# A home of its own, modulo 512 bytes, for each of seven weight slots

## The chip, the cores and the metric

The kernel runs on one core of a Trainium2 chip. The metric is device time in microseconds (us) of one execution, the median over several runs. Before the change it is 1622.57 us (three runs, 1621.14 to 1626.47).

## The reference, cut to what matters

Three transformer layers on one sequence of 256 tokens and width 1024, all in float32: a layer with dilated window attention, a gated linear attention layer, and a layer that joins attention over a context with a gated delta rule. Each ends in a gated feed-forward block. What matters here is the many products with weight matrices:

```
qkv = h @ a_w_in                                  # 1024 x 9216
g, u = split(rms_norm(h) @ ffn_w_gate_up)         # 1024 x 5632, two layers
h = h + (silu(g) * u) @ ffn_w_down                # 2816 x 1024
...
p = modulate(rms_norm_2(x), sh1, sc1) @ w_in      # third layer
x = x + g2 * conv_ffn(modulate(rms_norm_2(x), sh2, sc2), w_up, conv_w, conv_b, w_down)
```

## The kernel before, in words

**Weights in halves.** Every weight matrix is cut into chunks of 512 columns and 1024 rows, and each chunk into two *halves* of 4 x 128 rows by 512 columns (HK = 4, CW = 512), so that a half is 2048 float32 in each of 128 partitions, 8192 bytes. The halves are numbered in the order of their use by `Weights.add`. SyncE loads half h into raw slot h % 4 (`load`, L179 ff.) as soon as the half four places before it has been used. ScalarE copies it, rounded, into high slot h % 3 (`hi`, L191). VectorE writes the rest, raw minus high, into the low slot (`lo`, L218). A low slot lies on the same bytes as its raw slot: the subtraction works in place. So there are seven slots, four raw/low and three high.

**Three products for one.** `mm3` (L355 to L358) makes a product of float32 precision from three matmuls in the type float32r: stationary high with moving high (L356), stationary high with moving low (L357), stationary low with moving high (L358). Each matmul has its own weight load, so the same stationary block is loaded twice in a row and then its low part. In the profile's names of a matmul the first tensor behind the arrow is the moving one.

**Who moves and who stands.** Four helpers call `mm3`, and they differ in which side the slot is on:

- `chunk_tok` (L373), `last_tok` and the down projection (`down_pe`): the activations `xs` or `hid` stand (128 columns), the weight slot moves, 512 columns.
- `chunk_feat` (L388): the weight slot stands, `xs` moves, 256 columns, or 512 with `both`.
- `chunk_pairs` (L410), the up projections of the three feed-forward blocks (`ffn`): the weight slot stands, `xf` moves, 256 columns.
- `narrow`: small weights in `wzs` stand, `xs` moves.

**Order of the work.** One program order per engine is written out by hand, with semaphores between the engines. TensorE goes through the halves in order; ScalarE splits a half once the half three places before it is used, VectorE follows ScalarE, SyncE loads four ahead. The third layer's delta rule uses the slots as scratch memory while no weights are in them (`layer_c`, `slots`, L2928; `spare`, L305).

**Homes.** `build` places tensors by hand (L250 ff.). I call the start address of a tensor modulo 512 bytes its *home*. All rows inside the slots, `xs`, `xf` and `hid` that a matmul starts at are multiples of 512 bytes from the tensor's start, so a tensor's home is the home of every operand cut from it.

```
at[0] += (256 - at[0]) % 512
raw = place("raw", [P, NRAW, HK, CW])
wlo = nc.alloc_sbuf_tensor_at("wlo", [P, NRAW, HK, CW], F32R, offset=raw_at)
whi = place("whi", [P, NHI, HK, CW], F32R)
at[0] += -at[0] % 512
xs = place("xs", [P, 4, KT, SEQ], F32R)
xf = nc.alloc_sbuf_tensor_at("xf", [P, 2, KT, SEQ], F32R, offset=at[0] - 4 * 4 * KT * SEQ - 64)
```

So all seven slots have the home 256, `xs` and `hid` (and the `wzs` of the third layer) the home 0, and `xf` the home 448. Between the last slot and `xs` 256 bytes are free.

Of the kernel before, what the change touches and what calls it, by code (L numbers as in the profile page):

```python
# [22 lines left out]
F32 = mybir.dt.float32  # L23
F32R = mybir.dt.float32r
I32 = mybir.dt.int32
ALU = mybir.AluOpType
ACT = mybir.ActivationFunctionType
AX = mybir.AxisListType

P = 128  # L30
# [5 lines left out]
CW = 512  # L36
HK = 4
# [111 lines left out]

NRAW, NHI = 4, 3  # L150


class Weights:

# [24 lines left out]
    def load(self, h):  # L179
        sp, s = self.nc.sync, h % NRAW  # L180
        if h >= NRAW:
            sp.wait_ge(self.used.sem, h - NRAW + 1)
        for (k0, k1, c0, c1), src in self.src[h]:
            self.raw_in[s].inc_dma(sp.dma_start(self.raw[:, s, k0:k1, c0:c1], src))

    def hi(self, h):
        act, nk = self.nc.scalar, self.nk[h]
        act.wait_ge(self.raw_in[h % NRAW].sem, self.in_at[h])
        if h >= NHI:
            act.wait_ge(self.used.sem, h - NHI + 1)  # L190
        self.hi_ok.inc(act.activation(self.whi[:, h % NHI, 0:nk, :], self.raw[:, h % NRAW, 0:nk, :], ACT.Copy))  # L191

    def hi_quarter(self, h, k):
        act = self.nc.scalar
        if k == 0:
            act.wait_ge(self.raw_in[h % NRAW].sem, self.in_at[h])
            if h >= NHI:
                act.wait_ge(self.used.sem, h - NHI + 1)
        i_ = act.activation(self.whi[:, h % NHI, k, :], self.raw[:, h % NRAW, k, :], ACT.Copy)
        (self.hi_ok if k == HK - 1 else self.hi_part).inc(i_)  # L200

    def lo_quarter(self, h, k, part):
        dve = self.nc.vector
        if k == 0:
            dve.wait_ge(self.raw_in[h % NRAW].sem, self.in_at[h])
        if k == HK - 1:
            dve.wait_ge(self.hi_ok.sem, h + 1)
        else:
            dve.wait_ge(self.hi_part.sem, part)
        i_ = dve.tensor_tensor(self.wlo[:, h % NRAW, k, :], self.raw[:, h % NRAW, k, :], self.whi[:, h % NHI, k, :].bitcast(F32), ALU.subtract)  # L210
        if k == HK - 1:
            self.lo_ok.inc(i_)

    def lo(self, h):
        dve, nk = self.nc.vector, self.nk[h]
        dve.wait_ge(self.raw_in[h % NRAW].sem, self.in_at[h])
        dve.wait_ge(self.hi_ok.sem, h + 1)
        self.lo_ok.inc(dve.tensor_tensor(self.wlo[:, h % NRAW, 0:nk, :], self.raw[:, h % NRAW, 0:nk, :],  # L218
                                         self.whi[:, h % NHI, 0:nk, :].bitcast(F32), ALU.subtract))

    def of(self, h):

        return self.whi[:, h % NHI], self.wlo[:, h % NRAW]

    def wait_pe(self, h):
        self.nc.tensor.wait_ge(self.hi_ok.sem, h + 1)
# [25 lines left out]
def build(nc, ins, out, const_at, vec_at, row_at):  # L252
    pe, act, dve, pool, sp = nc.tensor, nc.scalar, nc.vector, nc.gpsimd, nc.sync
# [7 lines left out]
    at = [nc.sbuf_base + (-nc.sbuf_base) % 64]  # L261

    def place(name, shape, dt=F32, offset=None):
        n = int(np.prod(shape[1:]))
        t = nc.alloc_sbuf_tensor_at(name, shape, dt, offset=at[0] if offset is None else offset)
        if offset is None:
            at[0] += 4 * (n + -n % 8)
        return t
# [16 lines left out]

    at[0] += (256 - at[0]) % 512
    raw_at = at[0]
    raw = place("raw", [P, NRAW, HK, CW])
    wlo = nc.alloc_sbuf_tensor_at("wlo", [P, NRAW, HK, CW], F32R, offset=raw_at)
    whi = place("whi", [P, NHI, HK, CW], F32R)  # L290
    at[0] += -at[0] % 512
    xs = place("xs", [P, 4, KT, SEQ], F32R)
    xf = nc.alloc_sbuf_tensor_at("xf", [P, 2, KT, SEQ], F32R, offset=at[0] - 4 * 4 * KT * SEQ - 64)
# [8 lines left out]
    XS = 4 * KT * SEQ  # L302
    wide = place("wide", [P, arena_n + XS], offset=arena_at - 4 * XS)

    spare = nc.alloc_sbuf_tensor_at("spare", [P, (NRAW + NHI) * HK * CW], F32, offset=raw_at)  # L305

    class Carve:


        def __init__(self, start=0, end=arena_n, of=None):  # L310
            self.at, self.end = start, end
            self.of, self.zero = (wide, XS) if of is None else (of, 0)
# [200 lines left out]
    def first_norm(scale, chunk):  # L513
# [35 lines left out]
        def on_pe():  # L549
# [6 lines left out]
            for _ in range(16):  # L556
                pe.matmul(ps[:, 0, 0:P], ident, ident, start=True, stop=True)

        return load, on_act, on_dve, on_pe

    tile_ok = Signal(nc, "pe", "last_tile")
# [863 lines left out]
    class GateWeights:  # L1425


        def __init__(self):
            w_in = ins["b_w_in"][0]
            c = Carve(start=B_EARLY + 2 * KT * 2 * GLA_RANK)  # L1430
            wz = c(KT, 2 * GLA_RANK)
            self.zT, self.wg, self.gain = c(SEQ), c(2, QK), c(VW)
            self.end, self.rows_at, at_ = c.at, rows_in.n + 16, Stage()
            load, self.hi, self.lo, self.product, self.out_at = narrow([(w_in[:, 2 * QK + 2 * VW:], 0)], wz, wzs[0], 7, SEQ)
            at_.meet(act)
            load()
            load_row(self.gain, "b_out_norm")
            at_.meet(dve)
            lb_zero.inc(dve.memset(self.wg[0:32], 0.0))
            act.wait_ge(lb_zero.sem, 1)  # L1440
            lb_w.inc_dma(act.dma_start(self.wg[0:GLA_RANK, 0, :], ins["b_w_gate_f"][0]))
            lb_w.inc_dma(act.dma_start(self.wg[GLA_RANK:32, 1, :], ins["b_w_gate_b"][0]))
# [1474 lines left out]
    def layer_c(akv, z_chunks, pa, pd, outs, qkv_chunks, nxt, norm):  # L2917
# [8 lines left out]
        HALF, first_z = HK * CW, z_chunks[0][0]  # L2926

        def slots(raw_=None, hi=None):  # L2928

            at = (first_z + raw_) % NRAW if hi is None else NRAW + (first_z + hi) % NHI  # L2930
            return Carve(at * HALF, (at + 1) * HALF, spare)

        K, PT = ([KP[j], slots(2 + j)(GDN_HEADS, TT, P)][::1 - 2 * j] for j in range(2))
        XN = [c(GDN_HEADS, TT, P), slots(hi=2)(GDN_HEADS, TT, P)]
        cols_ = [c(2, GDN_HEADS, NT2) for _ in range(6)] + [c(GDN_HEADS, NT2), c(GDN_HEADS, TT)]
        G = c(CW)
# [3 lines left out]
        masks = gdn.rearrange("p t n -> p (t n)")[:, 0:2 * len(LEVELS) * P].rearrange("p (m n) -> p m n", n=P)  # L2940
        first = gdn.rearrange("p t n -> p (t n)")[:, 3 * CW:]
        r1, r2 = slots(hi=0), slots(hi=1)
        ring = (r1(2, CW), slots(1)(4, CW), r1(2, CW))
        gdn_heads(qkv, G, cols_, masks, gdn, K, XN, XT, PT, first, slots(0), slots(0), ring, [r2(CW) for _ in range(2)], z_chunks[0])
# [298 lines left out]
```

## Time and profile before

| | us |
|---|---|
| median of three runs | 1622.57 |
| the profiled execution, its own time | 1620.72 |
| its span, first to last instruction | 1619.4 |
| TensorE busy | 1569.6 |
| VectorE busy | 1083.0 |
| ScalarE busy | 792.1 |
| GpSimd busy | 288.1 |

The profiled execution is 1.85 us under the median, and its span 1.3 us under its own time. Matmuls overlap in the profile: the duration of one is longer than the distance from its start to the start of the next. That distance, here called the *spacing*, is what a matmul adds to TensorE's time; it is read from the first and the last start of a row of matmuls and their number.

### The profile page before, as it was taken

The page shows a single profiled execution, that of the slowest core. Times are in us where ns is not written, and L with a number is a line of the kernel's source. Part 1 is how long each engine was busy: PE and PEld are TensorE (multiplying, and loading weights), DVE is VectorE, ACT ScalarE, POOL GpSimd, SP SyncE. Part 2 cuts the span into 40 slices and gives each one's busy share as a digit, 9 for nine tenths or more (in the row PEclk, how much of TensorE's full clock was granted, in tenths as well). Part 3 has the DMA queues.
Part 4 walks back from the last instruction along what each step waited for, and adds up shares of the span by engine and source line. Part 5 has one row for each costly group of instructions (what it writes and reads, how often), then busy time and mean ns, then how long its engine had stood idle before and what let it go on. Part 6 is the DMA issues. An engine that isn't in the chain of part 4 may idle for free. (4 is left out here: it accounts for less than half of the span.)

```text
span 1619.4 us, 24724 instructions
## 1 busy us (share of the span) xinstructions
PE 1569.6 (97%) x9994; PEld 1387.5 (86%) x9994; DVE 1083.0 (67%) x1490; ACT 792.1 (49%) x1012; POOL 288.1 (18%) x247
## 2 busy tenths in 40 slices
PE   8999999999999999999999999988998999999997
PEld 7878878889998886899988878768998988889986
DVE  5868666578887566677556765356667655678854
ACT  5446565454433473544444464375433654356642
POOL 4654260000010000000001600006576000000000
PEclk9999999999999999999999999999999999999999
DMA  7553332177787351677544413100000354556543
GB/s 263 204 184 131 129 130 79 53 256 245 245 285 260 131 182 52 214 269 260 175 171 139 157 30 115 42 18 4 1 2 14 120 196 172 178 170 194 197 169 117
DMA packets 155392, 240.94 MB, mean 149 GB/s; under 512 B 12272, under 2 KB 80624, under 8 KB 155152
## 3 DMA queue, kind: packets, MB, share of 16 engines
q1 hardware_dynamic: 141632, 208.69, 38.3%
q0 software_dynamic: 6816, 27.08, 4.4%
q10 hardware_dynamic: 6832, 3.59, 0.8%
q8 instruction: 80, 1.31, 0.3%
q14 instruction: 32, 0.26, 0.1%
HBM read 238.29 MB, written 1.05 MB: 148 GB/s over the span
## 5 line engine op out<-in xcount | busy, mean ns | idle before, releaser
L218 DVE TENSOR_TENSOR wlo<-raw,whi 128x2048 fp32r<-128x2048 f32 x198 | 454.2, 2308 | 158.9 <-ACT whi L191 158.9
L191 ACT ACTIVATE whi<-raw 128x2048 fp32r<-128x2048 f32 x198 | 372.7, 1887 | 244.0 <-PE ps L358 170.2
L356 PE MATMUL ps<-xf,whi 128*128 128x256 f32 x1056 | 294.5, 279 | 3.9 <-DVE wlo L218 1.8
L358 PE MATMUL ps<-xf,wlo 128*128 128x256 f32 x1056 | 293.4, 278 | 0.0
L357 PE MATMUL ps<-xf,whi 128*128 128x256 f32 x1056 | 293.4, 278 | 0.0
L356 PE MATMUL ps<-whi,xs 128*128 128x512 f32 x672 | 267.4, 398 | 1.7 <-DVE wlo L218 0.7
L358 PE MATMUL ps<-whi,xs 128*128 128x512 f32 x672 | 262.2, 390 | 0.0
L357 PE MATMUL ps<-wlo,xs 128*128 128x512 f32 x672 | 261.7, 389 | 0.0
L356 PEld LDWEIGHTS ps<-xf,whi 128*128 128x128 f32 x1056 | 198.2, 188 | 6.7 <-issue 6.6
L357 PEld LDWEIGHTS ps<-xf,whi 128*128 128x128 f32 x1056 | 199.2, 189 | 0.0
L358 PEld LDWEIGHTS ps<-xf,wlo 128*128 128x128 f32 x1056 | 198.9, 188 | 0.0
L356 PEld LDWEIGHTS ps<-whi,xs 128*128 128x128 f32 x672 | 126.3, 188 | 28.0 <-issue 3.2
L358 PEld LDWEIGHTS ps<-whi,xs 128*128 128x128 f32 x672 | 126.1, 188 | 26.9
L357 PEld LDWEIGHTS ps<-wlo,xs 128*128 128x128 f32 x672 | 126.4, 188 | 24.3
L356 PE MATMUL ps<-whi,hid 128*128 128x512 f32 x264 | 103.4, 392 | 1.5 <-DVE wlo L218 1.5
L358 PE MATMUL ps<-whi,hid 128*128 128x512 f32 x264 | 102.8, 389 | 0.0
L357 PE MATMUL ps<-wlo,hid 128*128 128x512 f32 x264 | 102.8, 389 | 0.0
L1056 POOL TENSOR_TENSOR wide<-wide 128x512 f32<-128x512 f32 (+1 forms) x30 | 71.7, 2411 | 103.5 <-DVE wide L1043 99.0
L356 PE MATMUL ps<-xs,whi 128*128 128x256 f32 (+1 forms) x256 | 87.2, 341 | 1.9 <-DVE wlo L218 1.0
L950 DVE SCALAR_TENSOR_TENSOR wide<-wide,small 128x512 f32<-128x512 f32 x112 | 84.2, 751 | 5.7 <-DMA wide<-in_w_mod 1.7
L357 PE MATMUL ps<-xs,whi 128*128 128x256 f32 (+1 forms) x256 | 86.0, 336 | 0.0
L358 PE MATMUL ps<-xs,wlo 128*128 128x256 f32 (+1 forms) x256 | 86.0, 336 | 0.0
(381 smaller groups left out, 2495.5 us busy)
## 6 DMA issues: line engine op xcount, KB each, us to landing
raw<-in_ffn_w_gate_up SPq DMA_DIRECT2D x88, 512.0 KB, 4.7
raw<-in_a_w_in SPq DMA_DIRECT2D x72, 512.0 KB, 4.4
raw<-in_w_in SPq DMA_DIRECT2D x60, 512.0 KB, 4.3
wide<-in_w_mod POOLq DMA_DIRECT2D x24, 1024.0 KB, 7.4
raw<-in_w_up SPq DMA_DIRECT2D x44, 512.0 KB, 4.5
raw<-in_ffn_w_down SPq DMA_DIRECT2D x40, 512.0 KB, 4.6
raw<-in_b_w_in SPq DMA_DIRECT2D x24, 512.0 KB, 4.5
raw<-in_w_down SPq DMA_DIRECT2D x20, 512.0 KB, 4.0
```

Source lines behind the costliest of these rows:

```text
L191: self.hi_ok.inc(act.activation(self.whi[:, h % NHI, 0:nk, :], self.raw[:, h % NRAW, 0:nk, :], ACT.Copy))
L218: self.lo_ok.inc(dve.tensor_tensor(self.wlo[:, h % NRAW, 0:nk, :], self.raw[:, h % NRAW, 0:nk, :], self.whi[:, h % NHI, 0:nk, :].bitcast(F ...
L356: pe.matmul(o, ahi, bhi, start=start, stop=False)
L357: pe.matmul(o, ahi, blo, start=False, stop=False)
L358: return pe.matmul(o, alo, bhi, start=False, stop=stop)
L950: i_ = dve.scalar_tensor_tensor(a, self.half[:, s, k], by, a, ALU.mult, ALU.add)
L1056: i_ = pool.tensor_tensor(self.av[:, t], self.xv[:, t], bc(cos[:, t, :], 1, self.nh), ALU.mult)
```

## The change

Each slot becomes a tensor of its own. Raw and low slots 0 to 3 go to the homes 256, 320, 384 and 384, the three high slots to 448. The 256 free bytes are spent on it: three steps of 64 between slots, 64 behind the last. `xs`, `xf` and all that is placed behind them keep their addresses, and so does raw slot 0. No instruction is added or taken out; operands change their addresses. The scratch tensors of the delta rule move along with their slots.

```
+RAW_BELOW, HI_BELOW = (256, 192, 128, 128), (64, 64, 64)
...
-            self.raw_in[s].inc_dma(sp.dma_start(self.raw[:, s, k0:k1, c0:c1], src))
+            self.raw_in[s].inc_dma(sp.dma_start(self.raw[s][:, k0:k1, c0:c1], src))
...
-        self.hi_ok.inc(act.activation(self.whi[:, h % NHI, 0:nk, :], self.raw[:, h % NRAW, 0:nk, :], ACT.Copy))
+        self.hi_ok.inc(act.activation(self.whi[h % NHI][:, 0:nk, :], self.raw[h % NRAW][:, 0:nk, :], ACT.Copy))
...
-        return self.whi[:, h % NHI], self.wlo[:, h % NRAW]
+        return self.whi[h % NHI], self.wlo[h % NRAW]
...
-    raw = place("raw", [P, NRAW, HK, CW])
-    wlo = nc.alloc_sbuf_tensor_at("wlo", [P, NRAW, HK, CW], F32R, offset=raw_at)
-    whi = place("whi", [P, NHI, HK, CW], F32R)
+    slot_at = []
+
+    def slot_home(below):
+
+        at[0] += (512 - below - at[0]) % 512
+        slot_at.append(at[0])
+        return at[0]
+
+    raw, wlo, whi = [], [], []
+    for j, below in enumerate(RAW_BELOW):
+        raw.append(nc.alloc_sbuf_tensor_at(f"raw{j}", [P, HK, CW], F32, offset=slot_home(below))[:, :, :])
+        wlo.append(nc.alloc_sbuf_tensor_at(f"wlo{j}", [P, HK, CW], F32R, offset=at[0])[:, :, :])
+        at[0] += 4 * HK * CW
+    for j, below in enumerate(HI_BELOW):
+        whi.append(nc.alloc_sbuf_tensor_at(f"whi{j}", [P, HK, CW], F32R, offset=slot_home(below))[:, :, :])
+        at[0] += 4 * HK * CW
...
-            at = (first_z + raw_) % NRAW if hi is None else NRAW + (first_z + hi) % NHI
-            return Carve(at * HALF, (at + 1) * HALF, spare)
+            n = (first_z + raw_) % NRAW if hi is None else NRAW + (first_z + hi) % NHI
+            start = (slot_at[n] - raw_at) // 4
+            return Carve(start, start + HALF, spare)
```

## Rows read from the trace of the kernel before

**Rows 1.** The page: busy time of each engine, and the granted clock in 40 slices.
```profile
PE 1569.6 (97%) x9994; PEld 1387.5 (86%) x9994; DVE 1083.0 (67%) x1490; ACT 792.1 (49%) x1012; POOL 288.1 (18%) x247
PEclk9999999999999999999999999999999999999999
```

**Rows 2.** Waits of TensorE: who waited for whom, us in total, times, longest.
```profile
PE ps L552 <- DMA vec<-in_vecs: 6.5, 1, 6.5
PE ps L356 <- DVE wlo L218: 5.0, 7, 1.6
PE ps L2418 <- ACT wide L2608: 4.8, 3, 2.5
```

**Rows 3.** Groups by shape: count, busy us, mean ns, idle before and releasers.
```profile
L218 DVE TENSOR_TENSOR wlo<-raw,whi 128x2048 fp32r<-128x2048 f32 x192 | 447.1, 2342 | 151.7 <-ACT whi L191 151.7
L191 ACT ACTIVATE whi<-raw 128x2048 fp32r<-128x2048 f32 x192 | 366.4, 1913 | 224.3 <-PE ps L358 150.6 <-DMA raw<-in_ffn_w_gate_up 26.3 <-DMA raw<-in_ffn_w_down 24.9
L356 PE MATMUL ps<-xf,whi 128*128 128x256 f32 x1056 | 294.5, 279 | 3.9 <-DVE wlo L218 1.8 <-DVE xf L506 1.0 <-DVE xf L497 1.0
L356 PE MATMUL ps<-whi,xs 128*128 128x512 f32 x672 | 267.4, 398 | 1.7 <-DVE wlo L218 0.7 <-DVE xs L506 0.6 <-DVE xs L497 0.2
L356 PE MATMUL ps<-whi,hid 128*128 128x512 f32 x264 | 103.4, 392 | 1.5 <-DVE wlo L218 1.5
L356 PE MATMUL ps<-xs,whi 128*128 128x512 f32 x128 | 49.9, 390 | 0.9 <-issue 0.9
L356 PE MATMUL ps<-xs,whi 128*128 128x256 f32 x128 | 37.3, 292 | 1.0 <-DVE wlo L218 1.0
```

**Rows 4.** Timeline of TensorE in the third up projection: start us, us; 174 starts apart.
```profile
1439.94 0.28 PE L356 MATMUL ps<-xf,whi 128*128 128x256 f32 x1
...
1459.66 0.28 PE L356 MATMUL ps<-xf,whi 128*128 128x256 f32 x1
```

**Rows 5.** Timeline of TensorE in the second up projection: 168 starts apart.
```profile
689.88 0.28 PE L358 MATMUL ps<-xf,wlo 128*128 128x256 f32 x1
...
709.67 0.28 PE L358 MATMUL ps<-xf,wlo 128*128 128x256 f32 x1
```

**Rows 6.** Instructions on xf by up projection: duration ns min/median/max, first and last start.
```profile
L357 PE MATMUL ps<-xf,whi x352: 276/276/283, 334.7 to 462.4; 128*128 128x256 f32 x176
...
L357 PE MATMUL ps<-xf,whi x338: 278/281/281, 678.8 to 801.5; 128*128 128x256 f32 x169
...
L357 PE MATMUL ps<-xf,whi x352: 276/276/279, 1429.9 to 1549.2; 128*128 128x256 f32 x176
```

**Rows 7.** Timeline of TensorE, slot standing and xs moving, 256 columns: 78 starts apart.
```profile
541.46 0.28 PE L358 MATMUL ps<-xs,wlo 128*128 128x256 f32 x1
...
550.82 0.28 PE L358 MATMUL ps<-xs,wlo 128*128 128x256 f32 x1
```

**Rows 8.** Timeline of TensorE, slot moving, 512 columns: 174 starts apart.
```profile
19.99 0.39 PE L358 MATMUL ps<-whi,xs 128*128 128x512 f32 x1
...
59.43 0.39 PE L358 MATMUL ps<-whi,xs 128*128 128x512 f32 x1
```

**Rows 9.** Groups by shape from 1042 to 1047 us: wzs at home 0 standing, xs moving.
```profile
L356 PE MATMUL ps<-xs,wzs 128*128 128x512 f32 x8 | 3.1, 389 | 0.0
```

**Rows 10.** Timeline of TensorE behind a break, slot moving, 512 columns: 9 starts apart.
```profile
122.88 0.40 PE L357 MATMUL ps<-wlo,xs 128*128 128x512 f32 x1
...
124.97 0.39 PE L357 MATMUL ps<-wlo,xs 128*128 128x512 f32 x1
```

**Rows 11.** Instructions on g_halves, whose stationary operand is one column repeated (L2468): ns min/median/max.
```profile
L2468 PE MATMUL ps<-g_halves,g_pick x16: 276/283/365, 1235.0 to 1244.4; 128*128 128x256 f32 x16
```

**Rows 12.** Groups by shape: matmuls of the delta rule in plain float32, on scratch and elsewhere.
```profile
L2523 PE MATMUL ps<-spare 128*128 128x128 f32 x384 | 51.5, 278 | 0.0
L1203 PE MATMUL ps<-wide 128*128 128x128 f32 x256 | 34.4, 277 | 0.5 <-ACT wide L1314 0.2
```

**Rows 13.** DMA issues: count, KB each, median us from issue to landing.
```profile
raw<-in_ffn_w_gate_up SPq DMA_DIRECT2D x88, 512.0 KB, 4.7
raw<-in_w_down SPq DMA_DIRECT2D x20, 512.0 KB, 4.0
```

More of the change, by code:

```diff
@@ L198, in hi_quarter @@
                 act.wait_ge(self.used.sem, h - NHI + 1)
-        i_ = act.activation(self.whi[:, h % NHI, k, :], self.raw[:, h % NRAW, k, :], ACT.Copy)
+        i_ = act.activation(self.whi[h % NHI][:, k, :], self.raw[h % NRAW][:, k, :], ACT.Copy)
         (self.hi_ok if k == HK - 1 else self.hi_part).inc(i_)
@@ L209, in lo_quarter @@
             dve.wait_ge(self.hi_part.sem, part)
-        i_ = dve.tensor_tensor(self.wlo[:, h % NRAW, k, :], self.raw[:, h % NRAW, k, :], self.whi[:, h % NHI, k, :].bitcast(F32), ALU.subtract)
+        i_ = dve.tensor_tensor(self.wlo[h % NRAW][:, k, :], self.raw[h % NRAW][:, k, :], self.whi[h % NHI][:, k, :].bitcast(F32), ALU.subtract)
         if k == HK - 1:
@@ L217, in lo @@
         dve.wait_ge(self.hi_ok.sem, h + 1)
-        self.lo_ok.inc(dve.tensor_tensor(self.wlo[:, h % NRAW, 0:nk, :], self.raw[:, h % NRAW, 0:nk, :],
-                                         self.whi[:, h % NHI, 0:nk, :].bitcast(F32), ALU.subtract))
+        self.lo_ok.inc(dve.tensor_tensor(self.wlo[h % NRAW][:, 0:nk, :], self.raw[h % NRAW][:, 0:nk, :],
+                                         self.whi[h % NHI][:, 0:nk, :].bitcast(F32), ALU.subtract))
     def of(self, h):
-        return self.whi[:, h % NHI], self.wlo[:, h % NRAW]
+        return self.whi[h % NHI], self.wlo[h % NRAW]
     def wait_pe(self, h):
@@ L287, in build @@
     raw_at = at[0]
-    raw = place("raw", [P, NRAW, HK, CW])
-    wlo = nc.alloc_sbuf_tensor_at("wlo", [P, NRAW, HK, CW], F32R, offset=raw_at)
-    whi = place("whi", [P, NHI, HK, CW], F32R)
+    slot_at = []
[11 more added lines that the diff above has]
+        at[0] += 4 * HK * CW
+    raw_at = slot_at[0]
+    spare_n = (at[0] - raw_at) // 4
     at[0] += -at[0] % 512
@@ L303, in build @@
     wide = place("wide", [P, arena_n + XS], offset=arena_at - 4 * XS)
-    spare = nc.alloc_sbuf_tensor_at("spare", [P, (NRAW + NHI) * HK * CW], F32, offset=raw_at)
+    spare = nc.alloc_sbuf_tensor_at("spare", [P, spare_n], F32, offset=raw_at)
     class Carve:
```

## The prediction

> **What bounds the kernel now.** I read the page first: TensorE is busy for 97% of the span and at its full clock in every slice [rows 1], so the time is TensorE's. The list of its waits comes next [rows 2]: the longest is the first load of constants, 6.5 us, and all its waits for a low half together are 5.0 us in 7 waits. So neither the splitting on ScalarE and VectorE nor the loads end last anywhere; the sum of the spacings does. The groups by shape give the counts [rows 3]. `mm3` issues three matmuls for each L356, so there are 3 x 1056 = 3168 with xf (256 columns), 3 x (672 + 264) = 2808 with the slot moving (512 columns), 3 x 128 = 384 with xs moving and 512 columns, and 384 with 256 columns.
>
> Then the timelines, for the spacing. In the third up projection 174 starts take 19.72 us, 113.3 ns each [rows 4]; in the second, 168 take 19.79 us, 117.8 ns each [rows 5]; with xs moving and 256 columns 78 take 9.36 us, 120.0 ns each [rows 7]; with the slot moving and 512 columns 174 take 39.44 us, 226.7 ns each [rows 8]. The reader should see that equal work has three spacings. The durations follow them, 163 ns longer each time: 276, 281, 283 and 389 ns. That lets me date the states: 276 is the median of the first and of the third up projection, 281 of the second [rows 6].
>
> **What the change moves.** No instruction comes or goes; addresses move by 64, 128 or 192 bytes. I write the distance of two operands as home of the moving one minus home of the standing one, modulo 512.
> - Slot moving over xs or hid (2808 matmuls): 256 before; afterwards 448 for high, and 256, 320, 384, 384 for low.
> - Slot standing, xs moving (768): 256 before; afterwards 64 for high, and 256, 192, 128, 128 for low.
> - Slot standing, xf moving (3168): 192 before; afterwards 0 for high (two of three matmuls), and 192, 128, 64, 64 for low.
>
> **TensorE, term by term.** If the distance decided the spacing, 192 would be read from rows 4 to 6 and 256 from rows 7 and 8. But at the one distance 192 there are two spacings, 113.3 and 117.8, the one the rule in two blocks, the other all through the second [rows 6]. And where one column is repeated as the standing operand and the moving operand always starts at the same address (L2468), a single place shows durations of 276 and of 283 within 16 matmuls [rows 11]. So a stretch falls into one of several beats with all homes equal, and what chooses is how it starts. With 512 columns, distance 256 [rows 8] and distance 0 [rows 9] give the same 389 ns, that is 226.7 ns apart; I cost this group at nothing. For the 3168 matmuls on xf the bounds are the known beats. All at 113.3: the second block gains 1056 x 4.5 ns = 4.7 us. All at 120.0: two blocks lose 2112 x 6.7 = 14.1 us and one 1056 x 2.2 = 2.3 us, 16.4 us in sum. I take the present mixture, one block in three in the slower beat, since equal homes made it: 0, and keep -4.7 and +16.4. For the 384 with xs and 256 columns the bounds are 0 and 384 x 6.7 = -2.6 us; I take 0, as rows 7 show only one beat there.
>
> The Trainium skill, TensorE: Matmul & The Clock Gate, section on the back-to-back issue gap, puts a warm matmul at its columns over 2.4 GHz plus about 2.5 ns, 215.8 ns for 512 columns; the trace has 226.7. By that gap 3192 matmuls would have 35 us to give back, if the homes were what holds them up. The skill's page SBUF — State Buffer, section on who interferes with whom, gives TensorE two independent read ports, one for the moving operand and one for the weight load; by it a home changes nothing and the sum is zero. No row here shows the ports themselves.
>
> **The other engines.** The subtraction reads raw and high and writes on raw: 2342 ns in the mean, the copy 1913 ns [rows 3]. If other homes made either slower or faster, the path would see it through the waits for a low half, 5.0 us in all [rows 2]: a gain is at most that, and a loss of 100 ns in each split would show in those 7 waits alone, 0.7 us. What hides it: a half is 48 matmuls, 5.4 us on xf at 113.3 ns, and copy and subtraction together take 4.3 us, on two engines. I take 0. The loads keep their number and size. Loads of 512 KB land in 4.0 to 4.7 us [rows 13]; were each 0.7 us later, the cover is three halves, 16.3 us on xf, against 4.7 + 4.3 us. If that cover were gone, each late half would cost up to 0.7 us. I take 0. The delta rule's matmuls take 278 ns on scratch in the slots and 277 ns elsewhere [rows 12], so a shifted scratch is worth 384 x 1 ns at most, 0.4 us either way; 0.
>
> **The sum** is 0 against the profiled execution's own 1620.72 us, which lies 1.85 us under the median of the runs; I write 1621.
>
> **Rivals.** What a measurement of this kernel can tell from no change is about 0.3%, 4.9 us.
>
> *Slower, the high slots now share xf's home.* Place: the three up projections. If the distance does decide and 0 is as bad with 256 columns as 256 is [rows 7], two of three matmuls go to 120.0 and the third stays at 113.3, 117.8 in the mean: 2112 x 4.5 = 9.4 us more in the first and third block, nothing in the second, 2.6 us back from xs. That gives 1627.5; if the low ones go along, 1637.1. It decides from the point at which more than half of the first and third block have a duration above 276. For it: 120.0 is the only beat at distance 256 in rows 7, and the only stretches at 113.3 are at other distances. Against it: rows 6 and 11. A second, smaller way: high and low slots at different distances keep the 512-column stretches from settling. Behind a break 9 starts take 2.09 us, 232.2 ns each [rows 10], before they come to 226.7. Should that stay, 2808 x 5.5 = 15.4 us, 1636.
>
> *Faster, every stretch finds the short beat.* If the 117.8 and the 120.0 come from high and low parts at one home, both go to 113.3: -4.7 - 2.6 = -7.3 us, 1613.4. For it: the short beat exists at 192 and is the rule there. Against it: only a few low halves keep 192. A larger one: the 512 columns give up the same step of 6.7 ns, 2808 x 6.7 = 18.8 us, 1602; against it are the equal 389 ns of rows 8 and 9.
>
> *The change does not reach the path.* That the slots did not move is excluded by the diff; that a home is nothing to TensorE ends where the forecast does.
>
> **How the numbers follow.** No measurable change 0.37, at 1621, own range 1616 to 1625.5. Slower 0.32: 0.25 for the shared home at 1627.5 and up, 0.07 for the unsettled stretches. Faster 0.31: 0.26 at 1613.4 or a part of it, 0.05 for the 512 columns. Both signs together hold more than the forecast, so the range is wide: 1612 takes in the short beat everywhere with 1.4 us to spare, 1637 the shared home with the low slots along. Left out are 1602 and sums of both slower ways, with some 0.05 at each end, and less than 0.1 for what no case names.
>
> **What would show it.** Right: durations on xf still 276 in most blocks and 281 in some; 283 with xs; 389 with 512 columns; means near 2342 and 1913 ns on VectorE and ScalarE; the same waits of TensorE. The slower rival shows as 281 to 283 in all three blocks, or as 395 instead of 389 with 512 columns; the faster one as 276 in the second block and with xs. The forecast is wrong if a block's beat follows the homes: every stretch with one slot pair in one beat, with another in another, whatever it started from.

## The result, and the profile after

The changed kernel takes 1637.11 us in the median of four runs (1636.66 to 1637.91), the kernel before 1621.86 us beside it (1620.54 to 1626.47): a ratio of 1.0092, 95% interval [1.0077, 1.0107]. It is slower, by 0.9%. The profiled execution took 1636.66 us with a span of 1635.4 us, 15.9 us more than before.

The page of the changed kernel, busy time of each engine and granted clock, answers to [rows 1]:

```profile
PE 1588.8 (97%) x9994; PEld 1395.4 (85%) x9994; DVE 1083.5 (66%) x1490; ACT 793.2 (49%) x1012; POOL 288.1 (18%) x247
...
PEclk9999999999999999999999999999999999999999
```

As many instructions as before on every engine, VectorE and ScalarE within 1.1 us, TensorE 19.2 us busier, with a granted clock of 0.998 in the mean in both traces, the upper of its two levels. So the loss is TensorE's own. The list of waits, against [rows 2] (line numbers are 17 higher in this part of the code, 2 higher in the splitting):

```profile
PE ps L373 <- DVE wlo L220: 2.7, 5, 0.8
```

TensorE waits 2.3 us less for low halves than the 5.0 us of [rows 2]: it has become slower, and the splitting has not. That is in the groups by shape, against [rows 3] and [rows 12] (count, busy us, mean ns, idle before):

```profile
L220 DVE TENSOR_TENSOR wlo<-raw,whi 128x2048 fp32r<-128x2048 f32 x192 | 447.2, 2341 | 155.8 <-ACT whi L193 155.7
...
L2540 PE MATMUL ps<-spare 128*128 128x128 f32 x384 | 50.7, 275 | 0.0
```

2341 ns for 2342, 275 ns for 278. Loads of 512 KB land in 3.7 to 4.8 us, in the median of each group, where the trace before has 3.7 to 4.7 ([rows 13] show two of its groups, at 4.7 and 4.0). Then the instructions on xf by up projection, against [rows 6] (ns min/median/max, first and last start):

```profile
L374 PE MATMUL ps<-xf,whi x352: 277/281/285, 336.8 to 467.5; 128*128 128x256 f32 x176
...
L374 PE MATMUL ps<-xf,whi x352: 277/281/285, 679.8 to 807.7; 128*128 128x256 f32 x176
...
L374 PE MATMUL ps<-xf,whi x352: 277/281/285, 1439.9 to 1564.3; 128*128 128x256 f32 x176
```

All three blocks have a median of 281 ns now; before, two of three had 276. The first lasts 130.7 us from first to last start where it lasted 127.7, the third 124.4 where it lasted 119.3; the second lasts 127.9 us, where it lasted 127.6 (673.9 to 801.5).

Last the timeline of TensorE, in the order of time, each stretch by its first and last start: slot moving with 512 columns over a long stretch (171 starts), inside it a half in raw slot 0 (18 starts) and one in slot 2 (18), then xs moving with 256 columns (24) and with 512 (150), then xf moving with 256 columns in the third up projection (168):

```profile
19.95 0.40 PE L375 MATMUL ps<-whi,xs 128*128 128x512 f32 x1
...
39.52 0.40 PE L373 MATMUL ps<-whi,xs 128*128 128x512 f32 x1
...
43.74 0.40 PE L373 MATMUL ps<-whi,xs 128*128 128x512 f32 x1
...
50.68 0.39 PE L373 MATMUL ps<-whi,xs 128*128 128x512 f32 x1
...
54.80 0.39 PE L373 MATMUL ps<-whi,xs 128*128 128x512 f32 x1
...
59.37 0.39 PE L375 MATMUL ps<-whi,xs 128*128 128x512 f32 x1
...
547.91 0.28 PE L375 MATMUL ps<-xs,wlo 128*128 128x256 f32 x1
...
550.69 0.28 PE L375 MATMUL ps<-xs,wlo 128*128 128x256 f32 x1
...
1000.05 0.39 PE L375 MATMUL ps<-xs,wlo 128*128 128x512 f32 x1
...
1034.61 0.39 PE L375 MATMUL ps<-xs,wlo 128*128 128x512 f32 x1
...
1499.86 0.28 PE L375 MATMUL ps<-xf,wlo 128*128 128x256 f32 x1
...
1519.72 0.28 PE L375 MATMUL ps<-xf,wlo 128*128 128x256 f32 x1
```

Divide each stretch by its starts. Slot moving: 39.42 us / 171 = 230.5 ns, where [rows 8] have 226.7; the half in slot 0 has 234.4, that in slot 2 228.9. xs: 115.8 ns with 256 columns ([rows 7]: 120.0) and 230.4 with 512. xf: 118.2 ns, where [rows 4] have 113.3.

To see what that makes over the whole run I added up all distances from one start to the next in the two traces. A distance within 25 ns of the shortest known beat (113.3 or 226.7 ns) counts as a spacing, a longer one as a break, with what it has above that beat:

| group | matmuls | mean spacing before | after | us more |
|---|---|---|---|---|
| xf moving, 256 columns | 3168 | 115.0 | 118.1 | +9.9 |
| slot moving, 512 columns | 2808 | 227.4 | 231.3 | +10.6 |
| xs moving, 256 columns | 384 | 119.8 | 116.5 | -1.2 |
| xs moving, 512 columns | 384 | 226.8 | 230.9 | +1.6 |
| breaks in these groups | | | | -3.9 |
| the rest of TensorE's time | | | | -1.0 |

The sum is +16.0, against 15.9 in the span. It has to close, since these are all the distances from TensorE's first start to its last; what the table shows is where the loss is, and that the rest of TensorE's time changed by only 1.0 us. Two thirds of TensorE's matmuls carry it, half of it where the slot stands and half where it moves. Of the 3.9 us by which the breaks are shorter, 2.3 are the shorter waits for low halves above.

### The profile page after: what moved, and what is told of

Read it like the earlier page. It is cut to its first block and busy times, and to the rows that moved or that the text cites. A ratio compares the mean times of both kernels' runs of the same rounds, so it can differ in the third digit from the quotient of the medians.

```text
span 1635.4 us, 24724 instructions
## 1 busy us (share of the span) xinstructions
PE 1588.8 (97%) x9994; PEld 1395.4 (85%) x9994; DVE 1083.5 (66%) x1490; ACT 793.2 (49%) x1012; POOL 288.1 (18%) x247
```

## The experiments

Three theories went in. *Distance* (D): the spacing follows from the homes of the two operands, moving minus standing, modulo 512. *Start* (S), the prediction's: a stretch has one of several beats with homes equal, and how it starts chooses. *Mixed homes* (M): it is the difference of high and low slots that keeps stretches from settling. All kernels compute the whole of the reference. Diffs are against the changed kernel; where all homes are 256 the addresses are those of the kernel before.

**e1: raw and low slots back to 256, high slots alone at 448**

```diff
-RAW_BELOW, HI_BELOW = (256, 192, 128, 128), (64, 64, 64)
+RAW_BELOW, HI_BELOW = (256, 256, 256, 256), (64, 64, 64)
```

> Raw and low slots back at 256, only the high slots at 448. Theory D (the distance of homes sets the spacing): on xf two of three matmuls are at distance 0 and slow, so the mean on xf stays near 117.8 ns, and the time stays within 4 us of the changed kernel's 1637. Theory M (different homes of high and low keep a stretch from settling, whatever the distances): 512 columns stay near 231 ns instead of 226.7, xf near 118, again near 1637. Theory S (my forecast, the start chooses): back at 1622.

Measured: 1642.41 us (1642.32 to 1644.07), ratio 1.0125 [1.0096, 1.0154]. Its timeline, slot moving (168 starts), then xf (168 starts):

```profile
19.92 0.40 PE L373 MATMUL ps<-whi,xs 128*128 128x512 f32 x1
...
59.31 0.40 PE L373 MATMUL ps<-whi,xs 128*128 128x512 f32 x1
...
1499.92 0.28 PE L373 MATMUL ps<-xf,whi 128*128 128x256 f32 x1
...
1519.71 0.28 PE L373 MATMUL ps<-xf,whi 128*128 128x256 f32 x1
```

117.8 ns on xf and 234.5 ns with the slot moving. The high slots alone lose more than the whole change; the raw homes that go with them there give 5.3 us back. No theory had that: D and M said some 1637, S 1622.

**e2: the other part alone, high slots at 256, raw and low slots as in the change**

```diff
-RAW_BELOW, HI_BELOW = (256, 192, 128, 128), (64, 64, 64)
+RAW_BELOW, HI_BELOW = (256, 192, 128, 128), (256, 256, 256)
...
     raw, wlo, whi = [], [], []
+    for j, below in enumerate(HI_BELOW):
+        whi.append(nc.alloc_sbuf_tensor_at(f"whi{j}", [P, HK, CW], F32R, offset=slot_home(below))[:, :, :])
+        at[0] += 4 * HK * CW
```

(The high slots are placed first, so that the free bytes suffice.)

> High slots back at 256, raw and low slots at 256, 320, 384, 384 as in the change. Theory D: two of three matmuls on xf keep distance 192, so 113.3 ns with raw slot 0 and at most a third of the loss elsewhere, some 1625 to 1629. Theory M: only the halves of raw slot 0 settle (226.7 and 113.3 ns), three quarters do not, some 1633. Theory S: 1622.

Measured: 1628.55 us (1627.16 to 1629.77), 1.0043 [1.0031, 1.0056]. Slot moving (171 starts), then xf (174 starts):

```profile
19.86 0.39 PE L374 MATMUL ps<-whi,xs 128*128 128x512 f32 x1
...
59.46 0.40 PE L374 MATMUL ps<-whi,xs 128*128 128x512 f32 x1
...
1499.86 0.28 PE L376 MATMUL ps<-xf,wlo 128*128 128x256 f32 x1
...
1519.75 0.28 PE L376 MATMUL ps<-xf,wlo 128*128 128x256 f32 x1
```

231.6 and 114.3 ns. The total came as the distance theory had it, but for another reason: the loss is in the 512 columns, not on xf. By slot the halves have 226.9, 231.1, 233.3 and 233.3 ns with the slot moving (18 starts each). On xf they settle at 113.3 ns with slots 0, 2 and 3 (home 256 or 384), but for one half in slot 0 that has 117.8, and have 118.2 with slot 1 (home 320).

**e3: all seven slots at 448**

```diff
-RAW_BELOW, HI_BELOW = (256, 192, 128, 128), (64, 64, 64)
+RAW_BELOW, HI_BELOW = (64, 64, 64, 64), (64, 64, 64)
```

> All seven slots at 448, so high and low are at one home, and at distance 0 from xf. Theory D: all on xf at 120 ns, 16 us more than before, 1637 or so unless the 512 columns change. Theory M: everything settles, 226.7 ns with 512 columns and 113.3 or 117.8 ns on xf, 1618 to 1627. Theory S: 1622.

Measured: 1647.29 us (1645.76 to 1647.33), 1.015 [1.0125, 1.0174]. Slot moving (171 starts), then xf (165 starts):

```profile
19.87 0.40 PE L373 MATMUL ps<-whi,xs 128*128 128x512 f32 x1
...
59.78 0.39 PE L373 MATMUL ps<-whi,xs 128*128 128x512 f32 x1
...
1499.85 0.28 PE L373 MATMUL ps<-xf,whi 128*128 128x256 f32 x1
...
1519.65 0.28 PE L373 MATMUL ps<-xf,whi 128*128 128x256 f32 x1
```

Here all homes of slots are equal, and the stretches settle at 233.4 and 120.0 ns, not at 226.7 and 113.3. That ends the mixed-homes theory as the whole cause, and the start theory as far as distance 0 with 256 columns goes: every half of all three blocks has 120.0. The reader should compare the distances: 448 (192 above a whole 256) gives 233.4 with 512 columns, distance 0 gives 120.0 with 256.

**e7: the kernel before, with xf moved to home 0**

```diff
-RAW_BELOW, HI_BELOW = (256, 192, 128, 128), (64, 64, 64)
+RAW_BELOW, HI_BELOW = (256, 256, 256, 256), (256, 256, 256)
...
-    xf = nc.alloc_sbuf_tensor_at("xf", [P, 2, KT, SEQ], F32R, offset=at[0] - 4 * 4 * KT * SEQ - 64)
+    xf = nc.alloc_sbuf_tensor_at("xf", [P, 2, KT, SEQ], F32R, offset=at[0] - 4 * 4 * KT * SEQ - 0)
```

> The kernel before with xf's home moved from 448 to 0, the slots all at 256: distance 256 on xf instead of 192. Theory D: 120.0 ns on xf in all three blocks as with xs before, 3168 x 5.0 ns = 15.9 us more, 1637.5. Theory M and theory S: 113.3 or 117.8 ns, 1617 to 1627.

Measured: 1634.8 us (1633.35 to 1637.15), 1.0076 [1.0051, 1.0101]. xf (165 starts):

```profile
1499.93 0.28 PE L373 MATMUL ps<-xf,whi 128*128 128x256 f32 x1
...
1519.73 0.28 PE L373 MATMUL ps<-xf,whi 128*128 128x256 f32 x1
```

120.0 ns, in all three blocks, as the distance theory had it, and the slot moving stays at 226.7. No slot has moved and only 64 bytes of xf's home: the home of the other operand does the same. With e3 this makes the distance, not the slot's place, what the 120.0 hangs on (0 in one, 256 in the other).

**e4 and e5: all seven slots at 384, and at 320**

```diff
-RAW_BELOW, HI_BELOW = (256, 192, 128, 128), (64, 64, 64)
+RAW_BELOW, HI_BELOW = (128, 128, 128, 128), (128, 128, 128)
```

```diff
-RAW_BELOW, HI_BELOW = (256, 192, 128, 128), (64, 64, 64)
+RAW_BELOW, HI_BELOW = (192, 192, 192, 192), (192, 192, 192)
```

> All seven slots at 384. On xf the distance is 64: 113.3 or 117.8 ns by theory D. The slot moving over xs or hid is at distance 384: 226.7 ns if 512 columns like every even multiple of 64, and 233.3 as at 448 if only 0 and 256 are good; the first gives 1617 to 1626, the second 2808 x 6.6 ns = 18.5 us more. xs over a slot is at 128: 120.0 ns with 256 columns if even multiples are bad there.

> All seven slots at 320. On xf the distance is 128, an even multiple: 120.0 ns by theory D. The slot moving is at 320, an odd one: 233.3 ns. xs over a slot at 192: 113.3 or 117.8 ns with 256 columns. In sum near 1647, as with all at 448. If the odd and even rule is wrong and each distance has a value of its own, xf or the 512 columns come out otherwise.

Measured: e4 1638.78 us (1633.17 to 1639.76), 1.0094 [1.0067, 1.0121]; e5 1634.89 us in its one execution. e4, slot moving (171 starts):

```profile
20.03 0.39 PE L374 MATMUL ps<-wlo,xs 128*128 128x512 f32 x1
...
59.76 0.40 PE L374 MATMUL ps<-wlo,xs 128*128 128x512 f32 x1
```

e5, slot moving (174 starts), then xs moving with 512 columns (150), then xf (168):

```profile
20.01 0.39 PE L374 MATMUL ps<-wlo,xs 128*128 128x512 f32 x1
...
59.84 0.39 PE L374 MATMUL ps<-wlo,xs 128*128 128x512 f32 x1
...
999.96 0.40 PE L375 MATMUL ps<-xs,wlo 128*128 128x512 f32 x1
...
1034.96 0.40 PE L375 MATMUL ps<-xs,wlo 128*128 128x512 f32 x1
...
1499.90 0.28 PE L374 MATMUL ps<-xf,whi 128*128 128x256 f32 x1
...
1519.84 0.28 PE L374 MATMUL ps<-xf,whi 128*128 128x256 f32 x1
```

e4 has 232.3 ns with the slot moving (distance 384), and mostly 117.8 on xf (64). e5 has 228.9 (distance 320), 233.3 with xs moving (192) and 118.7 on xf (128). So both expectations fell, e4's as well, which had 226.7 or 233.3 for the slot moving: there are not two values, one for odd and one for even steps of 64, but others in between. And 233.3 at distance 192 here is the 233.4 of distance 448 in e3: with 512 columns the pattern has a period of 256 bytes.

**e6: high slots at 256, low slots at 448** (placed as in e2)

```diff
-RAW_BELOW, HI_BELOW = (256, 192, 128, 128), (64, 64, 64)
+RAW_BELOW, HI_BELOW = (64, 64, 64, 64), (256, 256, 256)
```

> High slots at 256, raw and low slots at 448. If each matmul has the spacing of its own distance, added up (theory D): xf (2 x 113.3 + 120.0) / 3 = 115.6 ns, 512 columns (2 x 226.7 + 233.3) / 3 = 228.9 ns, together 1.9 + 6.2 = 8 us over before, 1629. If high and low at different homes cost more than the sum (as 234.7 ns did with high at 448 and low at 256, where the sum is 231.1): 512 columns above 231, 1635 or more.

Measured: 1635.68 us (1635.0 to 1636.06), 1.0086 [1.0065, 1.0106]. xf (168 starts):

```profile
1499.90 0.28 PE L375 MATMUL ps<-xf,whi 128*128 128x256 f32 x1
...
1519.69 0.28 PE L375 MATMUL ps<-xf,whi 128*128 128x256 f32 x1
```

If the three matmuls of `mm3` each had their own distance's beat, xf would be at (2 x 113.3 + 120.0) / 3 = 115.6 ns and the slot moving at (2 x 226.7 + 233.4) / 3 = 228.9. The second is what the trace has (228.9, 174 starts in 39.83 us); on xf it is 117.8, 2.2 more, and 122.2 in some halves of the first block. With the slower beat of distance 192 in place of the faster, the mean of the three is (2 x 117.8 + 120.0) / 3 = 118.5, so 117.8 lies between the two sums and 122.2 above both. So mixed homes do cost something of their own in places: what is left of M. The total is as the expectation had it for such a cost, but it arose on xf and not, as expected, with 512 columns.

**e8 to e11: the kernel before with xf at 320, 480, 416 and 352** (the diff of e7 with -192, -32, -96 and -160 in place of -0; distances 64, 224, 160 and 96)

> The kernel before with xf's home moved from 448 to 320, the slots all at 256: distance 64 on xf instead of 192, all else as before. Theory D in the form that fits the first four runs (256 columns: 120.0 ns where the distance is an even multiple of 64, the short beat where it is an odd one): 113.3 ns in all three blocks if 64 lacks the slower beat of 117.8 that 192 has, 1617; the same mixture as before, 1617 to 1626, if it has it. If instead 192 alone is good and every other distance is bad: 120.0 ns, 1637.

> The kernel before with xf's home moved from 448 to 480: distance 224, half way between 192 (113.3 or 117.8 ns) and 256 (120.0). If the spacing follows the distance in steps finer than 64: a value of its own, perhaps one without the second beat, 1617 if it is 113.3 ns throughout. If only multiples of 64 count, it is as 192 or as 256: 1622 or 1635.

> The kernel before with xf's home at 416: distance 160, between 192 (113.3 or 117.8 ns) and 128 (118.7). In steps finer than 64 a value of its own, 1617 if it is 113.3 ns throughout; as 192, 1622; as 128, 1633.

> The kernel before with xf's home at 352: distance 96, between 64 (113.3 or 117.8 ns) and 128 (118.7). By a period of 256 and a likeness of 64 and 192, the mirror of 160; 1617 if 113.3 ns throughout, 1627 as at 64, 1633 as at 128.

Measured: e8 1627.25 us (1620.6 to 1634.07), 1.0034 [1.0019, 1.0049]; e9 1630.25 (1630.06 to 1631.27), 1.0058 [1.0037, 1.0079]; e10 1630.65 (1628.96 to 1632.21), 1.0061 [1.0042, 1.008]; e11 1634.75 (1632.98 to 1636.9), 1.0087 [1.0067, 1.0108]. e8, xf in the first up projection (168 starts) and in the second (177):

```profile
339.90 0.28 PE L374 MATMUL ps<-xf,whi 128*128 128x256 f32 x1
...
359.69 0.28 PE L374 MATMUL ps<-xf,whi 128*128 128x256 f32 x1
...
689.84 0.28 PE L374 MATMUL ps<-xf,whi 128*128 128x256 f32 x1
...
709.90 0.28 PE L374 MATMUL ps<-xf,whi 128*128 128x256 f32 x1
```

e11, xf in the third (165):

```profile
1499.95 0.28 PE L373 MATMUL ps<-xf,whi 128*128 128x256 f32 x1
...
1519.75 0.28 PE L373 MATMUL ps<-xf,whi 128*128 128x256 f32 x1
```

At distance 64 there are the two beats of distance 192, 117.8 and 113.3 ns, here with the slower one in the whole first block and in 14 of the second block's 22 halves. The profiled execution was the fastest of the twelve, which lie 13.5 us apart with all homes equal. If all of xf went from one beat to the other, that would be 3168 x 4.5 = 14.3 us (an estimate from the two beats); that the beats make this spread is not shown, as one execution was profiled. e11 has 120.0, e9 118.4 and e10 117.3 in the same place (171 starts in 20.24 and 20.06 us). But e10 has 120.0 in the first six halves of its first block (168 starts in 20.16 us) and 118.7 all through the second: three beats at one distance. The homes count in steps finer than 64 bytes, and none of the four brings a gain.

**e12: the kernel before, profiled once more**

Its source is that of the kernel before, with nothing edited; against the changed kernel the whole diff of the change is undone.

> The kernel before, unchanged, profiled a second time. If which of the two beats at distance 192 a stretch on xf falls into is left to how it starts, the blocks at 113.3 and at 117.8 ns are others than in the first profile (113.3, 117.8, 113.3), and the time goes in steps of some 4.7 us per block between 1616 and 1630. If homes alone decide, the same three blocks come back, and the spread of the runs has another cause.

Measured: 1620.1 us (1617.56 to 1624.88), 1.0001 [0.9986, 1.0016]. Instructions on xf by up projection:

```profile
L357 PE MATMUL ps<-xf,whi x352: 276/276/283, 335.1 to 462.8; 128*128 128x256 f32 x176
...
L357 PE MATMUL ps<-xf,whi x352: 276/281/282, 674.9 to 801.7; 128*128 128x256 f32 x176
...
L357 PE MATMUL ps<-xf,whi x352: 276/276/279, 1429.2 to 1548.6; 128*128 128x256 f32 x176
```

The medians 276, 281 and 276 of [rows 6] come again, in the same blocks. But 10 of the 66 halves are in the other beat: the first six of the first block have 117.8 ns now where they had 113.3, and the ninth to the twelfth of the second have 113.3 where they had 117.8. Here are 168 starts each: in the second block of e12 before a break and behind it, then the stretch behind the same break in the first profile:

```profile
699.90 0.28 PE L356 MATMUL ps<-xf,whi 128*128 128x256 f32 x1
...
719.69 0.28 PE L356 MATMUL ps<-xf,whi 128*128 128x256 f32 x1
...
721.96 0.28 PE L356 MATMUL ps<-xf,whi 128*128 128x256 f32 x1
...
741.00 0.28 PE L356 MATMUL ps<-xf,whi 128*128 128x256 f32 x1
```

```profile
720.93 0.28 PE L356 MATMUL ps<-xf,whi 128*128 128x256 f32 x1
...
740.72 0.28 PE L356 MATMUL ps<-xf,whi 128*128 128x256 f32 x1
```

117.8, 113.3 and 117.8 ns, all at the same addresses. The beat changes behind a break of 0.9 us, in which TensorE does eight small matmuls (L968). So it is in all five traces with several beats at one distance and all slots at one home (the kernel before, e4, e8, e10, e12): between two breaks a stretch on xf keeps one beat. At the distances 64, 160 and 192, then, the start theory holds in part: the distance says which beats there are, and which of them a stretch takes is settled where it starts. What decides it there is not shown; most stretches came back in the same beat, so it is hardly plain chance.

What all runs give together, spacing in ns by distance, from stretches with all slots at one home:

| distance (moving - standing) | 0 | 64 | 96 | 128 | 160 | 192 | 224 | 256 |
|---|---|---|---|---|---|---|---|---|
| 256 columns | 120.0 | 113.3 / 117.8 | 120.0 | 118.7 | 117.3 / 118.7 / 120.0 | 113.3 / 117.8 | 118.4 | 120.0 |
| 512 columns | 226.7 | 228.9 | | 232.4 | | 233.3 | | 226.7 |

(0, 64, 128 and 192 with 512 columns also hold the values of 256, 320, 384 and 448.) Where one distance was reached from two pairs of homes, the values agree: distance 128 with 256 columns has 118.7 with xf over slots at 320 (e5) and 118.8 with xs over slots at 384 (e4). The table comes near the changed kernel too. With each matmul at its own distance and the four raw slots in equal parts it gives 232.3 ns with the slot moving and, by the beat of 64 and 192, 118.2 to 119.3 on xf; the trace has 231.3 and 118.1. It says too why no kernel here beats the one before: its 2808 + 384 matmuls with 512 columns are at the best distance, and its 3168 on xf at one of the two best of the eight tried.

## Why the prediction was wrong

The forecast was no measurable change at 1621 us, with 0.37; the sign was wrong, and 1637.11 lies 0.1 us above the range's upper end. Point by point:

- **What bounds the kernel: held.** The loss is in TensorE's spacings; all else of its time changed by -3.9 (breaks) and -1.0 us.
- **The 512 columns, costed at nothing: the first step that failed.** The prediction put it so: "With 512 columns, distance 256 [rows 8] and distance 0 [rows 9] give the same 389 ns, that is 226.7 ns apart; I cost this group at nothing." The two points lie one period apart (e3, e5), so they had to be equal, and a flat line through them missed everything between: 228.9, 232.4 and 233.3 ns. The change moved all slots but raw slot 0 off the two good distances. Cost: +10.6 us with the slot moving, +1.6 with xs. The term also lacked a bound of its own in the sum; the nearest row of the trace with another spacing at 512 columns, [rows 10] at 232.2, stood only with a rival.
- **xf, "what chooses is how it starts", present mixture, 0: the second step that failed.** It was drawn from [rows 6, 11], two beats at one distance. They are real, and where a stretch starts does settle between them (e12), but they belong to the distances 192 and 64 (and three to 160, e10). At 0 and 256 there is only the 120.0 (e3, e7). From several beats at one distance it did not follow that the distance is nothing: it decides which beats there are. The prediction's own last sign shows it in the changed kernel: in each of the three blocks the halves in raw slot 1 have 119.1 ns and the others 117.7 to 118.0. Cost: +9.9 us in spacings, some of it given back by shorter breaks (+3.0 and +5.1 us in the length of the first and third block).
- **The slower rival, shared home: right in place and about right in size.** It priced +9.4 in the first and third block, nothing in the second, -2.6 from xs, 117.8 ns in the mean. Measured: 118.1 ns, +8.1 by block length, -1.2 from xs. But alone it gives 1627.5; its larger form, 1637.1 with the low slots along, meets the total by coincidence: the xf group lost 9.9 us and not 16.4, and the rest came from the 512 columns. That 1637.1 also leaves out the 2.6 us back from xs that the 1627.5 has; with them it would be 1634.5.
- **The second slower way, unsettled stretches, +15.4 us: right in the group of matmuls, wrong in mechanism.** Equal homes (e3) settle, at 233.4.
- **Both faster ways: no total is faster.** The short beat on xf in some three halves of four does exist (e2, slots 0, 2 and 3), yet the same homes cost some 10 us at 512 columns. xs with 256 columns gained 1.2 of its 2.6 us.
- **Everything else at 0: held.** Splitting, loads and scratch are where they were; the waits for low halves gave 2.3 of the 5.0 us that bounded them.

On the pages weighed in the prediction: in e7 64 bytes of xf's home alone move the spacing from 113.3 to 120.0 ns. By the Trainium skill, SBUF — State Buffer, section on who interferes with whom, TensorE reads the moving operand and the weights through two independent ports. The prediction concluded from this that a home changes nothing; that conclusion is what the traces contradict, by up to 6.7 ns a matmul, while no run shows the ports themselves. The shortest spacing of a long row with 512 columns in any run is 226.7 ns. By the Trainium skill, TensorE: Matmul & The Clock Gate, section on the back-to-back issue gap, an isolated matmul of 512 columns would have a gap of about 215.8 ns. No home tried brought a row nearer to that.

**What stays open.** What in the chip makes a distance good or bad was not shown. Nor was what at the start of a stretch chooses between 113.3 and 117.8 at 192 and 64. Nor why mixed homes do not add up: against the mean of its three members the changed kernel has 234.4 for 231.2 with slot 0 moving, but 228.9 for 233.0 with slot 2; e2 has 233.3 for 228.6 there, e1 234.5 for 231.2. Since the changed kernel mixes homes, the table comes within some 1 ns of its two large groups, but does not give its total.

## What to carry to other kernels

Where TensorE's spacing is the time, the start addresses of the two operands against each other are a parameter like any other: read the spacing from first and last start of a long row, per kind of matmul, before and after any tensor is moved. Several beats at one distance do not show that the distance is nothing. Two equal readings say nothing of what lies between them, least of all when they may be one period apart; cost such an untested distance by the worst beat that the trace has, not by nothing. And a move that helps one kind of matmul (256 columns with xs here, -1.2 us) moves the same slots against every other operand.

## What the runs showed of the hardware that had not been expected

- The spacing of float32r matmuls depends on moving home minus standing home: 226.7 to 233.3 ns with 512 columns, with a period of 256 bytes; 113.3 to 120.0 ns with 256 columns.
- 32 bytes are enough: with 256 columns 64, 96 and 128 give 113.3 or 117.8, 120.0 and 118.7 ns.
- At the distances 64, 160 and 192 with 256 columns there are several beats at the same addresses; a stretch keeps the one it starts with until the next break (e8, e10, e12).
- The pattern is another for 256 than for 512 columns: 0 is with 256 the best distance with 512 columns (226.7 ns), and both are among the slowest with 256 columns (120.0 ns).
- Distances do not always add: where `mm3` has two matmuls of one distance and one of another, the spacing with 512 columns came out between 4.1 ns below and 4.7 ns above the mean of the three, and with 256 columns up to 6.6 ns above it (e6, 122.2 for 115.6).
